# Waits of TensorE, GpSimd and SyncE put into the instruction that follows them

## The edit

GpSimd and SyncE now replay like ScalarE and VectorE: all waits of a record but the last are separate instructions, and the last is carried by the record's instruction. For TensorE, where a record is a function that issues several instructions, a small proxy stands in for the engine and attaches the last wait to the first matmul or transpose that the function issues. The order of instructions, the semaphores, their values and all data stay as they were.

```diff
+class _PEFirst:
+    def __init__(self, eng, wait):
+        self.eng = eng
+        self.wait = wait
+    def _wrap(self, ins):
+        if self.wait is not None:
+            ins._wait_ge(self.wait[0], self.wait[1])
+            self.wait = None
+        return ins
+    def matmul(self, *a, **k):
+        return self._wrap(self.eng.matmul(*a, **k))
+    def transpose(self, *a, **k):
+        return self._wrap(self.eng.transpose(*a, **k))
+
+def _replay_pe(eng, ops):
+    for waits, fn, inc in ops:
+        if fn is None or not waits:
+            for semh, val in waits:
+                eng.wait_ge(semh, val)
+            if fn is not None:
+                fn(eng).then_inc(inc[0], inc[1])
+        else:
+            for semh, val in waits[:-1]:
+                eng.wait_ge(semh, val)
+            prox = _PEFirst(eng, waits[-1])
+            ins = fn(prox)
+            assert prox.wait is None
+            ins.then_inc(inc[0], inc[1])
...
         @block.tensor
         def _(e):
-            _replay(e, ops['pe'])
+            _replay_pe(e, ops['pe'])
...
         @block.gpsimd
         def _(e):
-            _replay(e, ops['pool'])
+            _replay(e, ops['pool'], embed=True)
...
         @block.sync
         def _(e):
-            _replay(e, ops['sp'])
+            _replay(e, ops['sp'], embed=True)
```

## The program it belongs to

```python
h = _rmsnorm(x, g_pre_mix)
q, k, v, g, u, sv, a_ret, a_sgu = jnp.split(h @ w_in, ...)
y_ret = _retention_branch(q, k, v, g, ret_decay_logit, w_ret_o)   # chunks of 128, both directions
y_sgu = _sgu_branch(u, sv, ...)                                   # gelu, layernorm, 128x128 mixing
merged = jax.nn.sigmoid(a_ret) * y_ret + jax.nn.sigmoid(a_sgu) * y_sgu
x = x + _rmsnorm(merged @ w_out, g_post_mix)
hid = conv3(_rmsnorm(x, g_pre_ffn) @ w_up) + conv_b               # 1024 -> 5632, depthwise, 3 taps
a, b = jnp.split(hid, 2, axis=-1)
x = x + _rmsnorm((gelu(a) * b) @ w_down, g_post_ffn)              # 2816 -> 1024
```

## Baseline

| | before |
|---|---|
| timed, median of two | 3290.19 us |
| profiled execution, its own time | 3094.84 us |
| its span, slowest core (core 1) | 3093.3 us |
| spans of the eight cores | 3041.4 to 3093.3 us |
| mean granted TensorE clock, by core | 0.887 to 0.897 |
| PE busy | 2469.4 us (80%) |
| ScalarE busy | 1620.4 us (52%) |
| VectorE busy | 1600.8 us (52%) |
| GpSimd busy | 560.2 us (18%) |

### Its profile

The page is one execution under the profiler, slowest core; times in us unless marked ns, Lnnn a source line. Parts: engine busy times, 40 slices in busy tenths (PEclk is TensorE's granted clock), DMA queues, the critical chain, the costliest instruction groups (busy, mean ns, idle before and its releaser), DMA issues. The chain is left out here.

```text
span 3093.3 us, 45564 instructions; the slowest of 8 cores (3041.4 to 3093.3 us)
## 1 busy us (share of the span) xinstructions
PE 2469.4 (80%) x15100; PEld 1473.4 (48%) x15100; DVE 1600.8 (52%) x3632; ACT 1620.4 (52%) x2886; POOL 560.2 (18%) x616
## 2 busy tenths in 40 slices
PE   2488568778698786977969787588888888888898
PEld 1244234344344443434434343456666666666665
DVE  2376554453544535445354452555655566666564
ACT  3266445364453644536345362565655566666654
POOL 1000010201102011020110202122322233333233
PEclk9789779879799897988979889798999999999899
DMA  9944589445644446444485462900000001000000
GB/s 170 150 168 146 135 170 208 151 114 167 184 140 155 122 162 177 157 147 127 160 188 168 143 150 86 280 28 28 28 28 28 35 35 42 29 28 28 28 15 28
DMA packets 270483, 350.83 MB, mean 113 GB/s; under 512 B 26288, under 2 KB 228656, under 8 KB 270256
## 3 DMA queue, kind: packets, MB, share of 16 engines
q1 hardware_dynamic: 232208, 309.60, 31.5%
q0 software_dynamic: 38048, 38.31, 9.5%
HBM read 331.65 MB, written 89.65 MB: 136 GB/s over the span
## 5 line engine op out<-in xcount | busy, mean ns | idle before, releaser
L454 PE MATMUL pb<-wbuf,hT 128*128 128x512 bf16 x3584 | 850.4, 396 | 26.4 <-DVE sm L387 7.6
L1016 PE MATMUL pb<-HB,WUP 128*128 128x258 bf16 x5632 | 668.8, 281 | 26.5 <-DVE HB L998 24.2
L1032 DVE SCALAR_TENSOR_TENSOR acc<-pb,cw,acc 128x256 f32<-128x256 f32 x1408 | 580.7, 477 | 105.2 <-ACT acc L1021 78.6
L1016 PEld LDWEIGHTS pb<-HB,WUP 128*128 128x128 bf16 x5632 | 565.0, 101 | 130.8 <-issue 30.4
L454 PEld LDWEIGHTS pb<-wbuf,hT 128*128 128x128 bf16 x3584 | 359.5, 102 | 464.0 <-issue 104.4
L1021 ACT ACTIVATE acc<-pb,cb,cw 128x256 f32<-128x256 f32 x704 | 393.5, 566 | 185.7 <-PE pb L1016 174.2
L1042 POOL TENSOR_TENSOR actT<-ga,acc 128x256 bf16<-128x256 f32 x352 | 256.0, 729 | 540.1 <-ACT ga L1041 343.5
L1062 PE MATMUL pb<-WDN,actT 128*128 128x512 bf16 x1408 | 306.5, 379 | 3.4 <-POOL actT L1042 3.4
L891 POOL TENSOR_TENSOR gate<-m 128x512 bf16<-128x512 f32 x64 | 80.9, 1264 | 916.9 <-DVE m L888 916.9
L1062 PEld LDWEIGHTS pb<-WDN,actT 128*128 128x128 bf16 x1408 | 137.7, 98 | 166.5 <-issue 3.7
L1067 ACT ACTIVATE junk<-pb 128x512 bf16<-128x512 f32 x64 | 38.3, 598 | 234.9 <-PE pb L1062 234.9
(11 more groups left out here) (141 smaller groups left out, 2961.6 us busy)
## 6 DMA issues: line engine op xcount, KB each, us to landing
wbuf<-w_in_b SPq DMA_DIRECT2D x88, 1024.0 KB, 8.5
xst<-x SPq DMA_DIRECT2D x64, 512.0 KB, 7.1
wbuf<-wro_b SPq DMA_DIRECT2D x16, 1024.0 KB, 10.5
wbuf<-wso_b SPq DMA_DIRECT2D x16, 1024.0 KB, 10.3
wbuf<-wout_b SPq DMA_DIRECT2D x16, 1024.0 KB, 5.8
on<-x SPq DMA_DIRECT2D x32, 512.0 KB, 5.7
x_scr<-on SPq DMA_DIRECT2D x32, 512.0 KB, 3.4
X<-x_scr SPq DMA_DIRECT2D x16, 1024.0 KB, 4.9
```

The lines of the kernel that those rows point to most:

```text
L454: ins = e.matmul(bt[:], lhsT=srcT[:, kb, c * 128:(c + 1) * 128], rhs=wt[:, kb, :], start=(kb == 0), stop=(kb == 7))
L1016: ins = e.matmul(bt[:, 0:258], lhsT=WUP[:, kb, ch * 128:(ch + 1) * 128], rhs=hb[:, kb, :], start=(kb == 0), stop=(kb == 7))
L1032: P.op('dve', lambda e, ac=ac, bt=bt, ch=ch, tap=tap: e.scalar_tensor_tensor(out=ac[:], in0=bt[:, tap:tap + 256], scalar=cw[:, ch, tap:tap ...
```

## Forecast, written ahead of the run

TensorE, busy 80% of the span, was taken to bound both blocks. Seams (10 us) and restarts (3 us or less) gave 10 to 13 us off 3290, partly taken back by clock: 3280 us, 8 in 10 within 3235 to 3305.

## Measured

The edit saved 0.81% of the run time.

| | before | after |
|---|---|---|
| timed, median of all | 3105.45 us (10 runs) | 3078.95 us (11 runs) |
| timed, median of those below 3240 us | 3103.21 us (6 runs) | 3078.72 us (9 runs) |
| ratio | 1 | 0.9919, 95% interval 0.9903 to 0.9935 |
| profiled execution, its own time | 3094.84 us | 3076.89 us |
| spans of the eight cores | 3041.4 to 3093.3 us | 3030.9 to 3075.4 us |

The kernel became faster by 0.81%, about 25 us. The 3290.19 us known before the prediction came from two executions of a kind in which the cores of one die hold a lower clock and the time lies above 3240 us; four of ten executions before and two of eleven after were of that kind, and the ratio leaves them out.

A forecast was written before the change was run, and what follows sets the result against it.

The forecast's parts named there:

- the seams: Between back-to-back matmul groups: separate waits cost part of 13 to 38 ns per group; 39 us at most, a quarter counted, 10 us.
- the restarts: TensorE after real waits on ScalarE and VectorE: saves at most an instruction's issue at some 200 stalls, 3 us or less.
- take some back: TensorE's clock: a lower granted clock may take back part of the 10 to 13 us gain; no separate size.
- The feared loss: Weight loads at 704 and 640 groups no longer hidden: 98 ns each, 132 us, about 3420 us; slower by over 2%: 0.06.
- nothing that shows: GpSimd and SyncE: far from the end of anything, so their saved instructions should cost or bring nothing visible.

## Afterwards

### Why the prediction was wrong in its time and right in its direction

**Main cause.** TensorE restarts earlier after each real stall, because one instruction between the release and the matmul is gone. With TensorE's half of the change alone the kernel took 0.9931 of the time before (0.9904 to 0.9957), with SyncE's and GpSimd's half alone 0.9988 (0.9968 to 1.0008), where the whole change gives 0.9919. A stall of the up-projections on one VectorE result, the copy of a few edge columns, lasted 1.51 us with the wait carried, 1.61 with it separate, and 1.71 with a second separate wait behind it.

**The step that failed.** The prediction split the gain in two: 10 us at the seams, where one group of matmuls follows another without a stall, and 3 us or less at the restarts after a stall. It is the other way round: the seams gave nothing, and a restart, put at some 15 ns (3 us over 200 stalls) without a row for it, gave 83 to 104 ns in the mean. So that the kernel became faster, as forecast, was partly luck: most of the forecast gain was to come from a place that gave none. The range was missed for a further reason, its base of 3290 us (told below under the time).

**The chain at one restart.** The trace of before shows the two separate waits of a transpose group start at 2017.371 and 2017.476 us, 105 ns apart, the weight load at 2017.552 and the matmul at 2017.583; ScalarE's result had been ready at 2017.333. After, one separate wait starts 38 ns behind the result, and weight load and matmul follow it by 76 and 107 ns. Worked out over the traces of all cores, for the restarts that follow a result of a compute engine, the mean time from the end of the producer to the first matmul fell from 211 to 107 ns in the second, feed-forward block (31 on a core) and from 191 to 108 ns in the first (some 145); with a second separate wait at each record it rose to 315 and 286 ns. Behind the some 32 stalls on a core that a transfer ends, it fell from 210 to 109 ns, counted from the semaphore's update. In the transpose group the wait that ends the stall is still a separate one after the change, since the one carried had been fulfilled before; where a record has one wait alone, as behind the edge copy, the time fell from 146 to 57 ns. Whether carrying the wait that comes last would save more at the transposes was not tried. The Trainium skill's page "Perfetto Trace Analysis" (Per-instruction lifecycle) has an instruction of the sequencer wait in the sequencer itself, which fetches the next only when it is done, while a TensorE instruction waits in a wait queue, decoded already. The trace agrees with it so far as the 105 ns show, which lie between the two separate waits although the second is fulfilled already.

**The seams, counted at 10 us, gave nothing.** The prediction read an excess of 13 to 38 ns per group of eight over the time of its columns, and took a quarter of it for the cost of the separate waits. The 38 are a little too many, since the 32.32 us of 288 matmuls hold the modelled end of the last one; from start to start it is 111.7 ns each and 33 ns per group. That excess is spread over every matmul: in the up-projection, starts lie 111.6 ns apart inside a group and 112.6 across a seam, before and after alike. The separate waits are issued while matmuls run: in one stretch of before two of them start at 2403.304 and 2403.410 us, and the matmuls around them start at 2403.284, .397, .509 and .618, as evenly as elsewhere. Even a second one left the 32.32 us of 288 matmuls as they were. A mean over a stretch was taken for a cost at its boundaries, without looking at the boundary. The page "TensorE: Matmul & The Clock Gate" (Back-to-back issue gap) of the Trainium skill gives N/2.4 + 2.5 ns for one matmul at the full clock, 215.8 ns for 512 columns; the trace's 216 ns agree with it, and for 258 columns the 111.6 ns lie a little above its 110. The 131 ns per matmul that the same section of the Trainium skill states for a stream of 512-column matmuls is not what this stream shows.

**The restarts, counted at 3 us or less, are the larger traced part of the gain.** The prediction had the place and some 200 stalls right, but not the price: 200 times 0.1 us is 20 us. In the second block 31 restarts came 104 ns earlier, about 3.2 us; in the first some 145 came 83 ns earlier, about 12 us, and some 32 behind transfers 0.1 us, about 3 us. These are estimates: a restart that comes earlier shortens the kernel only where TensorE holds the rest up.

**The clock gave time, where the prediction had it take some back.** In the second block 590 matmuls per core started at the low clock before (581 to 599) and 541 after (529 to 552), counted by their weight loads, of which no record is missing; up-projection matmuls start 215 ns apart at the low level (1.2 GHz) and 112 at the high one (2.4 GHz), so 49 matmuls, nearly all of them up-projections, are about 5 us. With the 3.2 us of restarts that makes 8.2 of the 8.5 us that the second block lost. The count came back in other kernels: 541 with TensorE's half alone, 588 with the other half alone. The second block's last tile of 256 positions shows it on all eight cores: after a stall of 2.69 us from start to start its next 64 up-projection matmuls took 8.6 to 8.7 us, after one of 2.58 us they took 7.07 (starts of the weight loads). Windows of that stretch, core 1 before and core 0 after (length, PE busy, granted clock, DMA share, GB/s):

```profile
3001.50:3010.30 8.80, 8.79 (x65) 0.81 0.01 2
```

```profile
2985.60:2993.00 7.40, 7.33 (x65) 1.00 0.01 2
```

This is not a rule that shorter stalls keep the clock. With the waits taken in for the transposes and other small groups alone, that same stall was still 2.69 us and the 64 matmuls took 7.07 us on every core; with one wait more it was 2.79 us and six of eight cores showed 7.07. The stall also comes at another time in each of these kernels; whether that decides was not tried.

**The time.** The number itself, 3280 us, was taken off a base of 3290 us, the median of two early executions, although the profiled one, at 3094.84 us, stood beside it; the executions that the ratio uses took 3099 to 3106 us, and so the range of 3235 to 3305 missed the 3079 us: even all 39 us that the prediction allowed the seams, taken off 3290, are 3251. Within the ratio, 0.997 was forecast and 0.992 came. The feared loss, 98 ns of weight load exposed at every group, didn't occur: the trace of after does show the wait on the first weight load of a group, but the starts across a seam didn't move.

**What stays open.** Of the 25 us, 8.5 are located in the second block. For the first block the mean span over all cores helps, in which the shifts between cores average out: with TensorE's half alone it was 19.3 us shorter than before (3059.6 against 3078.9 us; only three executions), which leaves 10.8 us for the first block, near the 12 to 15 us worked out from its restarts. With SyncE's and GpSimd's half alone it was 6.3 us shorter (3072.6 us), and as the second block stayed at 1113.9 us there, this lies in the first; so the prediction's word that these two engines bring nothing that shows is right for the slowest core's time, within its interval, and not for the mean. Which transfer or operation came earlier by that half was not traced. Low-clock matmuls in the first block fell from 1523 to 1465 in the mean, but its length varies by tens of microseconds from core to core, and what they were worth is not known.

### What to carry to other kernels

In this kernel a separate wait of TensorE cost nothing where the engine still had work queued ahead of it, and about 0.1 us where the wait ended a real stall; so count the stalls, not the waits or the seams, and multiply. Where a record has several waits, see which of them ends the stall: only the last one is carried. To price a boundary, read the starts on both sides of it, and compare them with the starts inside a group. On TensorE look at the granted clock behind each stall as well: here it was worth more in the second block than the shorter stalls themselves (5 against 3.2 us), and it did not follow from the length of the stall alone.

### What the hardware showed that was not expected

In both profiled executions one core of each neighbouring pair (0 and 1, 2 and 3, 4 and 5, 6 and 7) ended block one 20 to 39 us behind the other, and for cores 0 and 1 the later one changed from one execution to the other. In before:

```profile
core 0: 3058.2 us, clock 0.889
core 1: 3093.3 us, clock 0.889
core 2: 3047.3 us, clock 0.893
core 3: 3083.3 us, clock 0.890
```

and after:

```profile
core 0: 3075.4 us, clock 0.891
core 1: 3050.0 us, clock 0.893
core 2: 3036.2 us, clock 0.895
core 3: 3069.6 us, clock 0.893
```

In before the gap is 35.2 us at the first up-projection of cores 0 and 1 and 35.1 at the end, so it arises in the first block and stays. This gap is larger than the change that was to be measured, and since the slowest core sets the time, a span of one core of one execution could not have shown the gain. What the two cores of a pair share was not tried.
